# A two-layer hybrid decoder on eight cores: phases joined, w_ada moved into the attention, a third FFN buffer pair

## The chip, the cores and the metric

One Trainium2 chip, all 8 cores, each running the same program on its own part of the batch; nothing is exchanged between cores. Core c takes half a prompt (2048 of 4096 positions of prompt c // 2, plus 384 positions of the other half before it, since every layer looks back) and 16 of the 128 sample sequences. The metric is the device time of one launch, in microseconds, of the slowest core.

## The reference

Two layers. In each, with a conditioning vector c per sequence:

```
mod = silu(c) @ w_ada + b_ada                  # six vectors of 1024: sh_a sc_a g_a sh_f sc_f g_f
h = rmsnorm(x, g_attn) * (1 + sc_a) + sh_a
q, k, v, zu, zv = split(h @ w_in)              # 8x64 | 2x64 | 2x64 | 512 | 512
a = sliding-window attention, 128 wide, sinks, on rope(rmsnorm(q)), rope(rmsnorm(k)), v
vg = layernorm(gelu(zv)) in 4 groups of 128
s = gelu(zu) * (causal 128x128 mix of vg per group + b_s)
x = x + g_a * (concat(a, s) @ w_out)
h = rmsnorm(x, g_ffn) * (1 + sc_f) + sh_f
hu = h @ w_ffn_in                              # 2 x 2816 columns
conv = causal depthwise convolution of width 3 over positions
x = x + g_f * ((silu(gate) * up) @ w_ffn_out)
```

The outputs are x for prompts and samples, the last keys and values, the layer-normed v rows of the samples and the last two rows of hu. All inputs are float32; the matmuls run in bf16 with float32 sums.

## The kernel before, in words

x stays on the chip as XT, 128 features by 8 by 2560 positions in float32. Everything else lives in one overlay of the on-chip memory, OV, laid out three times: for the opening, for the attention and for the FFN. Since the layouts share memory, phase_over (L358) stands between them: each of the five engine programs drains, counts up and waits until all five have. There are five: after the opening, and after each attention and each FFN.

**Opening.** SP loads the whole of x in eight pieces by feature, then constants. GpSimd's queue loads layer 0's w_ada in four pieces of 12 column chunks, two buffers (L1024); such a DMA casts float32 to bf16 on its way. TensorE multiplies each with silu(c) (17 columns: one prompt, 16 samples), VectorE adds b_ada, and 16 small instructions (L784, L785) turn sc into (1 + sc) g.

**Attention.** Positions come in blocks of 128 and tiles of two blocks, ten tiles. layer_flow writes one list of steps by hand, and every engine walks through it and issues its own part of each step, waiting on the others by semaphores. Of the steps: sq, nrm, xr and h norm and modulate a tile (square, sum by a matmul with ones, VectorE L826 scales, ScalarE L638 modulates); zv and u are the gated branch's projections with gelu; lnst, lnr and xh are its layer norm (xh: VectorE subtracts and multiplies by group at L855, GpSimd multiplies by the gain at L1063); qkv projects q, k and v, ss, qn and rope norm and rotate them (rope on GpSimd, L1048 to L1056), tqk transposes; sc computes the scores of one kv head against both key blocks into two banks, ScalarE takes exp of both (L664), mask multiplies by 0 or 1 (L861), pv multiplies by v; z is the spatial mix; wo and xadd project out and add into XT. Work of the next tile is interleaved with that of this block. nrm, zv, u, tqk and wo share a ring of two PSUM banks: each waits until the consumer of the last but one is done (ring_free, L396).

Before it, w_in and w_out are loaded by GpSimd's queue, small tables by SP, and a setup (masked spatial weights, bias) is computed, on which xr of the first tile waits.

**FFN.** Three passes of two subs of 390 (layer 0) or 368 (layer 1) positions. The up-projection loops over 22 f; for each f and sub (index v = 2f + sub) two groups of 8 matmuls, gate and up, fill two PSUM banks. ScalarE evacuates each with the last tap of the convolution (L755), VectorE adds the other two (L987, L989), ScalarE takes silu (L760), GpSimd multiplies gate and up (L1109). conv has two buffers, so ScalarE waits at v for the product of v - 2, and TensorE for VectorE's v - 2:

```
e.wait_ge(*DVE_CONV.at((A.n, v - 2, half, 0)))   # L575, TensorE
e.wait_ge(*POOL_ACT.at((A.n, v - 2)))            # L740, ScalarE
```

w_ffn_in comes in five buffers, w_ffn_out in three, both through GpSimd's queue, issued between its products. In layer 0 each f begins with one chunk of layer 1's w_ada: TensorE waits for its DMA (L564), multiplies, and only then goes on; GpSimd issues the load of chunk ch + 2 after the product of f's second sub (L1094). The down-projection of a pass is 8 m by 2 subs by 22 matmuls (L594), with the next pass's norm between them.

L379 is a helper: all groups of 8 matmuls carry it.

Of the kernel before, what the change touches and what calls it, by code (L numbers as in the profile page):

```python
# [6 lines left out]
F32 = mybir.dt.float32  # L7
# [17 lines left out]
    ("w_ada0", [4 * 128, 8 * 1536]), ("w_ada1", [48 * 128, 8 * 128]), ("b_adaT", [128, 2 * 48]), ("g_attnT", [128, 16]), ("g_ffnT", [128, 16]),  # L25
# [60 lines left out]

def layer_flow(l):
# [16 lines left out]
    steps = [("sq", tiles[0], 0)] + modulate(tiles[0]) + [("sq", tiles[1], 0)] + gelus(tiles[0]) + modulate(tiles[1])  # L104
    for B in blks[0:2]:
        steps += [("qkv", B, 0), ("ss", B, 0), ("qn", B, 0), ("rope", B, 0)]
    steps += stats(tiles[0]) + [("xh", B, 0) for B in tiles[0].full] + [("tqk", blks[0], 0)]
    for i, B in enumerate(blks):
# [34 lines left out]
        steps += [("z", B, 0)] if attn else []  # L143
    for p in range(4):
        steps += [("wo", tiles[-1], p), ("xadd", tiles[-1], p)]
    return tiles, blks, steps
# [12 lines left out]
class Pass:  # L159


    def __init__(self, l, p, t0, widths, last):
# [6 lines left out]
                       (t0 + widths[0], self.subs[1].XW, 2 + widths[0], widths[1])]  # L169

# [13 lines left out]
def build_nc(values):  # L184
# [10 lines left out]
    with st:  # L195
# [1134 lines left out]
```

## Time and profile before

| | us |
|---|---|
| median of 3 timed runs | 2443.37 (2435.84 to 2472.12) |
| the profiled execution | 2430.53, its slowest core's span 2429.0 |
| spans of the 8 cores | 2412.3 to 2429.0, mean granted TensorE clock 0.898 to 0.903 |
| TensorE matmul, VectorE, ScalarE, GpSimd busy | 1776.7, 1230.2, 982.5, 609.9 |

The profile is of the slowest core. Busy time is read by engine and stretch; the clock is the share of 2.4 GHz that TensorE was granted; in the timeline the bracket tells how long the engine had been idle and what ended that. The stages of that core: opening to about 132 us, attention of layer 0 to 563, its FFN to 1411, attention of layer 1 to 1840, its FFN to the end.

### The profile page before, as it was taken

To read this page: it belongs to the slowest core of one execution; us is meant where nothing else is said; L and a number is where in the kernel's file an instruction comes from. 1 tells how busy PE (TensorE), PEld (TensorE's weight loads), DVE (VectorE), ACT (ScalarE), POOL (GpSimd) and SP (SyncE) were. 2 spreads that over 40 slices of the span, in tenths; PEclk is the share of its full clock that TensorE was granted. 3 is DMA by queue.
4 is the path that set the end of the run, shared out by engine and by line. 5 is a ranking of instruction groups with operands and counts; after the bars stand their busy time and mean duration, and the time that the engine had idled before them with its cause. 6 is when DMAs were issued, how large, how long until landed. Compare 5 with 4: busy or idle time off the path is not lost.

```text
span 2429.0 us, 32771 instructions; the slowest of 8 cores (2412.3 to 2429.0 us)
## 1 busy us (share of the span) xinstructions
PE 1776.7 (73%) x11671; PEld 1043.6 (43%) x11671; DVE 1230.2 (51%) x2419; ACT 982.5 (40%) x1792; POOL 609.9 (25%) x809
## 2 busy tenths in 40 slices
PE   0127787775666896668888936787766999999888
PEld 0114454543333453334544523454444555555445
DVE  0014665754444434444467314756644864864772
ACT  0025555534232422324246225555424553553650
POOL 0002322231222202222033102323221431430430
PEclk9997899987787897878999967998977999999999
DMA  9870000024534525345254360000023754764635
GB/s 206 177 131 1 1 1 1 1 27 77 98 69 78 89 50 99 70 76 89 46 105 79 73 123 1 1 1 1 1 27 64 132 101 105 132 101 104 117 59 120
DMA packets 54326, 172.19 MB, mean 71 GB/s; under 512 B 13968, under 2 KB 17044, under 8 KB 52376
## 3 DMA queue, kind: packets, MB, share of 16 engines
q0 software_dynamic: 43712, 142.86, 34.8%
q1 hardware_dynamic: 10456, 27.24, 3.5%
q8 instruction: 98, 1.61, 0.3%
q14 instruction: 60, 0.49, 0.1%
HBM read 301.42 MB, written 11.49 MB: 129 GB/s over the span
## 4 chain that ended last, share of the span: by engine, by line
PE 30%; DVE 22%; issue 21%; ACT 10%; POOL 7%; DMA 6%; SPq 3%; DVEq 0%; ACTq 0%; POOLq 0%
PE ps_pv L594 12%; PE ps_ring L379 9%; POOL sb_OV L1109 6%; DVE sb_OV L989 5%; DVE sb_OV L987 5%; PE ps_qkv L379 4%; ACT sb_OV L755 4%; PE ps_scores L379 4%; DVE sb_OV L855 3%; DMA sb_OV<-w_in 3%; SPq L1137 2%; DVE sb_OV L826 2%; DMA sb_OV<-w_ada 2%; ACT sb_OV L638 1%; DVE sb_OV L861 1%
## 5 line engine op out<-in xcount | busy, mean ns | idle before, releaser
L379 PE MATMUL ps_qkv<-sb_OV 128*128 128x370 bf16 (+4 forms) x2720 | 559.6, 367 | 49.9 <-DVE sb_OV L989 18.5
L1109 POOL TENSOR_TENSOR sb_OV<-sb_OV 128x368 bf16<-128x368 f32 (+2 forms) x264 | 260.0, 985 | 820.5 <-ACT sb_OV L760 715.1
L379 PE MATMUL ps_ring<-sb_OV 128*128 128x256 bf16 (+2 forms) x2216 | 328.4, 311 | 118.7 <-ACT sb_OV L638 52.2
L379 PEld LDWEIGHTS ps_qkv<-sb_OV 128*128 128x128 bf16 x2720 | 282.1, 108 | 308.6 <-issue 188.4
L379 PE MATMUL ps_scores<-sb_OV 128*128 128x370 bf16 (+2 forms) x2112 | 365.1, 326 | 22.3 <-DVE sb_OV L989 17.0
L755 ACT ACTIVATE sb_OV<-ps_qkv,sb_small 128x368 f32<-128x368 f32 (+2 forms) x264 | 167.7, 667 | 499.2 <-PE ps_qkv L379 397.5
L594 PE MATMUL ps_pv<-sb_OV 128*128 128x368 bf16 (+2 forms) x2112 | 344.4, 325 | 11.0 <-DVE sb_XT L965 7.3
L379 PEld LDWEIGHTS ps_ring<-sb_OV 128*128 128x128 bf16 x2216 | 219.6, 107 | 223.4 <-issue 184.7
L987 DVE SCALAR_TENSOR_TENSOR sb_OV<-ps_qkv,sb_small,sb_OV 128x368 f32<-128x368 f32 (+2 forms) x264 | 161.0, 610 | 238.6 <-ACT sb_OV L755 238.2
L379 PEld LDWEIGHTS ps_scores<-sb_OV 128*128 128x128 bf16 x2112 | 202.1, 98 | 180.9 <-issue 57.1
L594 PEld LDWEIGHTS ps_pv<-sb_OV 128*128 128x128 bf16 x2112 | 206.6, 98 | 146.6 <-issue 15.6
L379 PE MATMUL ps_ring<-sb_scT,sb_OV 128*128 128x17 bf16 x768 | 28.1, 175 | 297.1 <-DMA sb_OV<-w_ada 202.6
L755 ACT ACTIVATE sb_OV<-ps_scores,sb_small 128x368 f32<-128x368 f32 (+2 forms) x264 | 167.3, 666 | 108.2 <-POOL sb_OV L1109 101.2
L987 DVE SCALAR_TENSOR_TENSOR sb_OV<-ps_scores,sb_small,sb_OV 128x368 f32<-128x368 f32 (+2 forms) x264 | 160.6, 608 | 96.2 <-ACT sb_OV L755 95.9
L1048 POOL TENSOR_TENSOR sb_OV<-sb_OV 128x640 f32<-128x640 f32 (+1 forms) x39 | 63.5, 1628 | 541.0 <-DVE sb_OV L880 541.0
L861 DVE TENSOR_TENSOR sb_OV<-sb_OV,sb_msk 128x1024 bf16<-128x1024 bf16 x74 | 62.2, 841 | 213.4 <-ACT sb_OV L664 213.4
L989 DVE SCALAR_TENSOR_TENSOR sb_OV<-ps_qkv,sb_small,sb_OV 128x368 f32<-128x368 f32 (+2 forms) x264 | 161.7, 613 | 9.3
L989 DVE SCALAR_TENSOR_TENSOR sb_OV<-ps_scores,sb_small,sb_OV 128x368 f32<-128x368 f32 (+2 forms) x264 | 161.7, 613 | 9.3
L379 PEld LDWEIGHTS ps_ring<-sb_scT,sb_OV 128*128 128x128 bf16 x768 | 24.8, 102 | 313.6 <-issue 313.0
L965 DVE SCALAR_TENSOR_TENSOR sb_XT<-ps_pv,sb_MOD,sb_XT 128x368 f32<-128x368 f32 (+2 forms) x80 | 48.6, 611 | 178.7 <-PE ps_pv L594 178.5
L760 ACT ACTIVATE sb_OV<-sb_OV 128x368 f32<-128x368 f32 (+2 forms) x264 | 136.1, 515 | 1.6 <-DVE sb_OV L989 1.4
L638 ACT ACTIVATE sb_OV<-sb_OV,sb_MOD 128x256 bf16<-128x256 f32 (+1 forms) x152 | 81.2, 589 | 103.6 <-DVE sb_OV L826 103.5
(118 smaller groups left out, 1673.8 us busy)
## 6 DMA issues: line engine op xcount, KB each, us to landing
sb_OV<-w_ffn_in POOLq DMA_DIRECT2D x132, 512.0 KB, 6.1
sb_OV<-w_ffn_out POOLq DMA_DIRECT2D x48, 704.0 KB, 7.7
sb_OV<-w_ada POOLq DMA_DIRECT2D x4, 3072.0 KB, 39.4
sb_OV<-w_ada POOLq DMA_DIRECT2D x48, 256.0 KB, 3.8
sb_XT<-xT SPq DMA_DIRECT2D x8, 1280.0 KB, 52.5
sb_OV<-w_in POOLq DMA_DIRECT2D x8, 896.0 KB, 21.3
yT<-sb_XT SPq DMA_DIRECT2D x2, 2944.0 KB, 11.5
sb_OV<-w_out POOLq DMA_DIRECT2D x2, 2048.0 KB, 41.7
```

Of the source, the lines that this page charges most:

```text
L379: ins = e.matmul(out, a, b, start=i == 0, stop=i == len(pairs) - 1)
L594: ins = e.matmul(PS[4 + u % 2][:, 0:B.OW], WD[n % NWD][:, f, :], actT[:, f, o:o + B.OW], start=f == 0, stop=f == NF - 1)
L638: ins = e.activation(hA[T.par][:, k, 0:T.pw], tmp[arg % 2][:, c, 0:T.pw], AF.Identity, bias=MOD[l][:, k, 0:1], scale=MOD[l][:, 8 + k, 0:1])
L755: e.activation(conv[half][v % 2][:, 0:B.OW], ps[:, 2:B.N], AF.Identity, bias=conv_bT[:, l, j:j + 1], scale=conv_wT[:, l, 2, j:j + 1]).then ...
L760: e.activation(cg, cg, AF.Silu)._wait_ge(*DVE_CONV.at((A.n, w, 0, 0))).then_inc(*ACT_SILU.up((A.n, w)))
L855: ins = e.tensor_scalar(zg, zg, mv[:, B.b, g, 0:1], lnr[:, B.b, g:g + 1], ALU.subtract, ALU.mult)
L861: e.tensor_tensor(p, p, m, ALU.mult)._wait_ge(*ACT_P.at((B.n, arg))).then_inc(*DVE_MASK.up((B.n, arg)))
L965: e.scalar_tensor_tensor(xs, yb[:, 0:B.W], MOD[l][:, 40 + m, 0:1], xs, ALU.mult, ALU.add)._wait_ge(*PE_DOWN.at((A.n, u))).then_inc(*DVE_FX ...
L987: e.scalar_tensor_tensor(dst, ps[:, 1:B.N - 1], conv_wT[:, l, 1, j:j + 1], dst, ALU.mult, ALU.add)._wait_ge(*ACT_CONV.at((A.n, v, half))). ...
L989: e.scalar_tensor_tensor(dst, ps[:, 0:B.N - 2], conv_wT[:, l, 0, j:j + 1], dst, ALU.mult, ALU.add)._wait_ge(*DVE_CONV.at((A.n, v, half, 1) ...
L1048: e.tensor_tensor(qkn[:, c0:640], qkn[:, c0:640], gqk[:, c0:640], ALU.mult)._wait_ge(*DVE_QN.at(B.n)).then_inc(*POOL_ROPE.up((B.n, "g")))
L1109: e.tensor_tensor(actT[:, f, o:o + B.OW], conv[0][v % 2][:, 0:B.OW], conv[1][v % 2][:, 0:B.OW], ALU.mult)._wait_ge(*ACT_SILU.at((A.n, v))) ...
```

## The change

- **No phase barriers.** phase_over is gone. The overlays of attention and FFN are laid out so that weights of the one do not lie on late buffers of the other, and each first use of shared memory waits for the last use before it. Layer 1's w_in is loaded in three parts (by columns: zv, u, qkv) while layer 0's last down-projection runs, its tables too; w_out and the spatial weights after it. The norm and modulation of layer 1's first two tiles stand within that down-projection, those of each FFN's first pass within the last two blocks of its attention (steps fq, fn, fs), where the w_ffn_in loads are issued too.
- **w_ada in column pairs.** Both layers' w_ada is one input of 48 pairs of chunks. Eight pairs (sh and sc of layer 0) come first into eight buffers. The other 40 are steps "ada" in layer 0's list: four before the first block, then two or three in each block, with two buffers and a place in the PSUM ring. GpSimd waits at each for TensorE's product and issues the load after next. VectorE folds 1 + sc and g in as it evacuates (modulation).
- **x by tiles** of 256 positions: 0 and 1 first, 2 after w_in's u part has landed, the rest after its qkv part.
- **Three buffer pairs in the FFN**: conv and the PSUM bank pairs (0, 2, 6) rotate by three.
- **Scores by key block**: sc computes both kv heads against one key block, the two matmuls reading different halves of the 128 rows; exp and mask go by key block.
- **Layer norm on GpSimd**: xh is one small VectorE instruction for a tile (-mean * rstd) and four GpSimd tensor_scalar of 128 columns for a block ahead of the gain.

The core of the diff:

```diff
-    steps = [("sq", tiles[0], 0)] + modulate(tiles[0]) + [("sq", tiles[1], 0)] + gelus(tiles[0]) + modulate(tiles[1])
+    opening = [[("sq", tiles[i], 0)] + modulate(tiles[i]) for i in range(2)]
+    steps = gelus(tiles[0])
...
-    steps += stats(tiles[0]) + [("xh", B, 0) for B in tiles[0].full] + [("tqk", blks[0], 0)]
+    steps += stats(tiles[0]) + [("xh", B, 0) for B in tiles[0].full] + [("tqk", blks[0], 0)] + ada(4) + [("setup", None, 0)]
...
         steps += [("qkv", proj, 0)] if proj else []
+        steps += ada(1)
...
+        steps += [("fs", None, q)] if f is not None else []
         steps += [("xadd", before, p) for p in h2]
+        steps += ada(2 if i % 8 == 4 else 1)
...
+            def ada_pair(out, w):
+                for c in range(2):
+                    ins = group(out[:, c * 17:c * 17 + 17], [(w[:, k, c * 128:c * 128 + 128], scT[:, k, :]) for k in range(8)])
+                return ins
...
+                    elif kind == "ada":
+                        e.wait_ge(*WAP_IN[X % 2].at(X))
                         ring_free(kind, X, arg)
+                        ada_pair(bank_of(kind, X, arg)[:, 0:34], WAp[X % 2]).then_inc(*PE_MOD.up(X))
...
-                        if l == 0 and ch < 48:
-                            e.wait_ge(*WA_IN[ch % 2].at(ch))
-                            if ch >= 1:
-                                e.wait_ge(*DVE_MOD.at((1, ch - 1)))
-                            group(PS[7][:, 0:17], [(WA[ch % 2][:, k, :], scT[:, k, :]) for k in range(8)]).then_inc(*PE_MOD.up((1, ch)))
...
-                                if v >= 2:
-                                    e.wait_ge(*DVE_CONV.at((A.n, v - 2, half, 0)))
...
+                                if A.turn(v) >= 3:
+                                    e.wait_ge(*DVE_CONV.at((*A.before(v), half, 0)))
...
-                            if v >= 2:
-                                e.wait_ge(*POOL_ACT.at((A.n, v - 2)))
...
+                            if A.turn(v) >= 3:
+                                e.wait_ge(*POOL_ACT.at(A.before(v)))
...
+                    if kind == "ada":
+                        if X + 2 < 48:
+                            e.wait_ge(*PE_MOD.at(X))
+                            load_ada(X + 2)
...
+                        e.wait_ge(*DVE_LNB.at(B.T.n))
+                        for j in range(4):
+                            zg = g[:, 128 * j:128 * j + 128]
+                            ins = e.tensor_scalar(zg, zg, lnr[:, B.b, j:j + 1], lnb[:, B.b, j:j + 1], ALU.mult, ALU.add)
...
+            e.wait_ge(*INIT.at("ones"))
+            for i in range(2):
+                norm_x(plans[0][0][i])
+            e.wait_ge(*SILU_C.at(0))
+            for j in range(NPRE):
+                e.wait_ge(*WAF_IN[j].at(j))
+                o = 34 * (j % 4)
+                ada_pair(PS[0 if j < 4 else 2][:, o:o + 34], WAf[j]).then_inc(*PE_MOD.up(j))
...
+                    tables(0)
+                    e.wait_ge(*PE_MOD.at(NPRE - 1))
+                    spatial(0)
+                    e.wait_ge(*WINU_IN.at(0))
+                    load_x(2)
+                    e.wait_ge(*WINQ_IN.at(0))
+                    for i in range(3, 10):
+                        load_x(i)
```

## Rows read from the trace of the kernel before

**Rows 1.** From the page: the span, and busy time with its share by engine.

```profile
span 2429.0 us, 32771 instructions; the slowest of 8 cores (2412.3 to 2429.0 us)
...
PE 1776.7 (73%) x11671; PEld 1043.6 (43%) x11671; DVE 1230.2 (51%) x2419; ACT 982.5 (40%) x1792; POOL 609.9 (25%) x809
```

**Rows 2.** Busy us by stretch: from:to, length, engines, then clock, DMA share, GB/s.

```profile
80.60:165.50 84.90, 13.73 (x394) 11.71 (x394) 8.97 (x27) 11.33 (x15) 4.51 (x15) 1.00 0.86 143
...
337.21:374.98 37.77, 29.32 (x226) 18.79 (x227) 23.78 (x52) 20.78 (x36) 11.03 (x15) 0.95 0.00 1
...
563.00:585.00 22.00, 4.52 (x25) 2.02 (x26) 8.71 (x14) 17.52 (x22) 3.77 (x7) 0.73 0.90 154
...
585.00:828.40 243.40, 166.46 (x878) 85.17 (x875) 110.47 (x194) 75.51 (x130) 65.92 (x87) 0.79 0.43 76
...
828.40:890.10 61.70, 61.08 (x378) 36.10 (x376) 19.56 (x31) 20.54 (x27) 6.17 (x10) 1.00 0.51 85
...
890.10:1132.20 242.10, 165.59 (x874) 84.91 (x872) 110.83 (x195) 75.44 (x130) 65.77 (x87) 0.80 0.42 75
...
1197.80:1350.50 152.70, 126.95 (x728) 67.95 (x727) 103.26 (x175) 85.19 (x213) 53.19 (x63) 0.96 0.44 77
...
1411.00:1447.50 36.50, 2.91 (x11) 1.22 (x12) 7.78 (x25) 11.15 (x14) 3.44 (x13) 0.53 0.86 159
...
1840.00:1861.00 21.00, 5.28 (x17) 2.10 (x18) 8.35 (x13) 16.84 (x22) 2.64 (x5) 0.57 0.83 159
...
2047.00:2168.00 121.00, 114.60 (x693) 64.57 (x692) 97.44 (x169) 69.67 (x128) 51.63 (x64) 1.00 0.67 129
...
2235.00:2373.00 138.00, 116.69 (x705) 65.69 (x703) 100.06 (x173) 83.29 (x217) 52.98 (x64) 1.00 0.52 102
```

**Rows 3.** Timeline: start, us, engine, instructions, [idle before <-releaser]; the opening.

```profile
107.04 2.71 PE L379 MATMUL ps_ring<-sb_scT,sb_OV 128*128 128x17 bf16 x96 [20.37 <-DMA sb_OV<-w_ada]
...
126.51 2.71 PE L379 MATMUL ps_ring<-sb_scT,sb_OV 128*128 128x17 bf16 x96 [16.76 <-DMA sb_OV<-w_ada]
...
165.58 6.08 PE L379 MATMUL ps_ring<-sb_OV 128*128 128x512 bf16 x40 [22.64 <-DMA sb_OV<-w_in]
...
185.04 1.89 PE L379 MATMUL ps_ring<-sb_OV 128*128 128x512 bf16 x8
```

**Rows 4.** From the page, DMA issues: KB of one, median us to landing.

```profile
sb_OV<-w_ada POOLq DMA_DIRECT2D x4, 3072.0 KB, 39.4
...
sb_XT<-xT SPq DMA_DIRECT2D x8, 1280.0 KB, 52.5
```

**Rows 5.** Timeline, TensorE at the start of two f's, layer 0's up-projection.

```profile
603.78 0.36 PE L379 MATMUL ps_ring<-sb_scT,sb_OV 128*128 128x17 bf16 x8 [5.18 <-DMA sb_OV<-w_ada]
...
616.26 0.36 PE L379 MATMUL ps_ring<-sb_scT,sb_OV 128*128 128x17 bf16 x8 [5.10 <-DMA sb_OV<-w_ada]
```

**Rows 6.** Timeline, two groups of 392 columns with nothing awaited.

```profile
889.96 2.81 PE L379 MATMUL ps_qkv<-sb_OV 128*128 128x392 bf16 x16
...
892.61 2.82 PE L379 MATMUL ps_scores<-sb_OV 128*128 128x391 bf16 x16
```

**Rows 7.** Timeline, ScalarE's evacuation in layer 1's up-projection.

```profile
1878.46 1.21 ACT L755 ACTIVATE sb_OV<-ps_qkv,sb_small 128x368 f32<-128x368 f32 x2 [1.20 <-POOL sb_OV L1109]
```

**Rows 8.** Timeline, two groups of 370 columns with nothing awaited.

```profile
2048.34 2.67 PE L379 MATMUL ps_scores<-sb_OV 128*128 128x370 bf16 x16
...
2050.85 2.67 PE L379 MATMUL ps_qkv<-sb_OV 128*128 128x370 bf16 x16
```

**Rows 9.** Timeline, attention: two TensorE gaps, VectorE's layer norm, a small GpSimd instruction.

```profile
180.49 0.45 POOL L1048 TENSOR_TENSOR sb_OV<-sb_OV 128x128 f32<-128x128 f32 x1 [44.55 <-DVE sb_OV L880]
...
337.21 9.06 PE L379 MATMUL ps_ring<-sb_OV 128*128 128x512 bf16 x48 [3.88 <-ACT sb_OV L638]
...
357.92 5.08 DVE L855 TENSOR_SCALAR sb_OV<-sb_OV 128x128 f32<-128x128 f32 x8
...
367.02 0.64 PE L498 MATMUL ps_pv<-sb_OV 128*128 128x65 bf16 x16 [3.71 <-DVE sb_OV L861]
```

More of the change, by code:

```diff
@@ L143, in layer_flow @@
         steps += [("z", B, 0)] if attn else []
+    assert not pairs_left
     for p in range(4):
         steps += [("wo", tiles[-1], p), ("xadd", tiles[-1], p)]
-    return tiles, blks, steps
+    return tiles, blks, opening, steps
 class Sub:
@@ L261, in build_nc @@
-        rstd = ca.take([256], F32)
+        hA = [ca.take([8, 256], BF16) for _ in range(2)]
+        at_tmp = ca.raw(2 * 2 * 256 * 4)
+        tmp = [ca.view(at_tmp + 2048 * i, [2, 256], F32) for i in range(2)]
+        rstd = ca.take([256], F32)
+        qkn = ca.take([640], F32)
+        at_ra = ca.raw(640)
+        ra = ca.view(at_ra, [160], F32)
+        tmpx = ca.view(at_ra, [128], F32)
+        rt = ca.take([160], F32)
+        at_tables = ca.off
+        lng = ca.take([2, 512], F32)
+        gqk = ca.take([640], F32)
@@ L283, in build_nc @@
+        bias2 = ca.take([2, 512], BF16)
+        at_private = ca.off
+        vf32 = ca.take([128], F32)
         bst = ca.take([4, 6], F32)
@@ L427, in attention, with norm_ffn @@
+            def norm_ffn(A, q):
+                x0, w, c, pw = A.pieces[q]
+                group(PS[q][:, 0:w], [(ones[:], hF[:, k, c:c + w]) for k in range(8)], ACT_NORM.at((A.n, q, "sq"))).then_inc(*PE_NORM.up((A.n, q)))
+            def attention(l):
+                tiles, blks, opening, steps = plans[l]
                 for kind, X, arg in steps:
                     if kind == "nrm":
-                        T = X
+                        norm_x(X)
+                    elif kind == "setup":
+                        if l == 1:
+                            for half in range(2):
+                                e.wait_ge(*DVE_CONV.at(((0, 2), 2 * NF - 1, half, 0)))
+                        e.wait_ge(*DVE_WST.at((l, 1)))
+                        e.wait_ge(*POOL_ONES.at((l, "z1")))
+                        for var in range(2):
+                            ins = e.matmul(S[0:2, var, :], z1[:, 0:2], WsT[:, var, :, :], start=True, stop=True)
+                        ins.then_inc(*PE_BIAS.up(l))
+                    elif kind == "ada":
+                        e.wait_ge(*WAP_IN[X % 2].at(X))
@@ L1025, in _, with load_win, load_ada @@
-            e.wait_ge(*C2_IN.at("all"))
-            phase_over(e, 1)
-            def attention(l):
-                tiles, blks, steps = plans[l]
+            def load_win(l, part):
+                c0, c1, S = ((1280, 1792, WINZ_IN), (768, 1280, WINU_IN), (0, 768, WINQ_IN))[part]
+                src = I["w_in"][l * 128:(l + 1) * 128, :].rearrange("p (k c) -> p k c", k=8)
+                e.dma_start(out=WIN[:, :, c0:c1], in_=src[:, :, c0:c1]).then_inc(*S.up(l, 16))
+            def load_ada(j):
+                e.dma_start(out=WAp[j % 2][:, :, :], in_=I["w_ada"][j * 128:(j + 1) * 128, :].rearrange("p (k c) -> p k c", k=8)).then_inc(*WAP_IN[j % 2].up(j, 16))
@@ new lines, in _ @@
+            for j in range(NPRE):
+                e.dma_start(out=WAf[j][:, :, :], in_=I["w_ada"][j * 128:(j + 1) * 128, :].rearrange("p (k c) -> p k c", k=8)).then_inc(*WAF_IN[j].up(j, 16))
+            for part in range(3):
+                load_win(0, part)
+            e.dma_start(out=idb[:], in_=I["ident"][:, :]).then_inc(*IDB_IN.up(0, 16))
+            e.dma_start(out=msk[:, :, :, :], in_=I["masks"].rearrange("p (m b n) -> p m b n", m=3, b=2)).then_inc(*MSK_IN.up(0, 16))
+            for j in range(NPRE, NPRE + 2):
+                load_ada(j)
```

770 lines of the change are left out of this document (432 added, 338 removed).

## The prediction, made before the changed kernel ran

> **What bounds the kernel now.** I read the page's busy shares first [rows 1]: TensorE is busy 73% of 2429.0 us, VectorE 51%, and no engine fills the span. So I cut the span at the kernel's own stages and read busy time and granted clock stage by stage [rows 2]. Three things are to be seen.
>
> First, the opening and the three places where a phase ends are stretches without matmuls: the first useful projection starts at 165.58 us, released by the load of w_in, and the four w_ada pieces before it come 19.5 us apart, each awaited from the DMA [rows 3]. Between the phases 22.0, 36.5 and 21.0 us pass with 3 to 5 us of matmul [rows 2].
>
> Second, layer 0's FFN does the same work as layer 1's with columns 6% wider, yet its first two up-projections take 243.4 and 242.1 us against 121 us for nearly the same stretch in layer 1 [rows 2]. The timeline shows why: every f begins with the eight w_ada matmuls, TensorE has been idle 5.1 us for their DMA, and the f's are 12.5 us apart [rows 5]. It is a circle: the load of chunk ch+2 is issued by GpSimd behind the multiplication that ends f, TensorE waits for it, and all that follows waits for TensorE. With the waits the granted clock averages 0.79 and 0.80, between the levels of 1.2 and 2.4 GHz.
>
> Third, where no w_ada is awaited, ScalarE's first evacuation of a half pair is released by GpSimd 1.20 us late [rows 7], since conv has two buffers. Two groups of 16 matmuls then start 2.80 us apart (rows 2: 121.0 us for 43.2 of them), 3.13 us in the last pass with the samples. Unhindered they start 2.51 us apart at 370 columns [rows 8] and 2.65 us at 392 [rows 6].
>
> In the attention a pair of blocks takes 37.77 us with TensorE busy 29.32 [rows 2]. Two gaps stand out, 3.71 us for the mask, which stands on VectorE behind eight layer-norm instructions (5.08 us), and 3.88 us for the modulated x [rows 9].
>
> **The change part by part**, against the profiled execution's 2430.5 us (the median of the three timed runs is 2443.4, 0.5% more).
>
> 1. *w_ada out of layer 0's FFN, third buffer pair.* With three buffers ScalarE waits for a product that was begun one half earlier. Its work per half, 69.67/43.2 = 1.6 us or 83.29/44.1 = 1.9 us in the sample pass, then fits beside the matmuls, and so does VectorE's: 97.44 us over 43.2 halves is 2.26 us. GpSimd needs 51.63/43.2 = 1.2 us. So TensorE's pace is next: 44 halves by 2.65 = 116.6 us a pass. Pass 0 gives 243.4 - 117 = 126, pass 1 242.1 - 117 = 125, pass 2 152.7 - 117 = 36: **287 us**. Layer 1: 2.80 to 2.51 over 88 halves is 26, 3.13 to 2.51 over 44 is 27, less 1 for a cold start: **52 us**. VectorE is the next engine, 0.25 us behind, so the other bound is that it sets the pace with its waits: 0.15 us more a half over 264 halves, 40 us. I take TensorE's pace, as rows 6 and 8 are this loop unhindered. The down-projections, 61.7 us with TensorE busy 61.08, keep their length.
> A rule speaks against this sum. The row shows the FFN at a granted clock of 1.00, the 2.4 GHz level, over 121 us with TensorE 95% busy, while eight cores run this program [rows 2]. The Trainium skill, TensorE: Matmul & The Clock Gate, section "Seeing it yourself", says that a die with three cores in dense matmuls is held at 13/16 of that clock; by it the FFN's matmuls would take 23% longer, an estimate from that page. The trace of before disagrees with it.
>
> 2. *The opening.* Weights cast on the way come at 3 MB (as written) in 19.5 us [rows 3, 4], 6.5 us per MB. x (8 pieces, 10 MB) and the first two pieces had landed by 80.6 us [rows 2, 4], so x took about 40 us, 4 us per MB. Ahead of the first projection now stand 4 MB of w_ada pairs, 1 of w_in, 2 of x and 1.3 of tables and constants: 33 + 13 us, and with 3 us of start and 3 of modulation it begins near 52; u's part adds 7 and the qkv part with x tile 2 some 14, so block 0's q/k/v starts near 73 instead of 172, and the projection of 185.04 [rows 3] would start near 86. But four w_ada steps stand before it in TensorE's order, and the last two are loads that GpSimd issues only after both rotaries and the layer norm, behind w_out (2 MB). On the same engines x tiles 3 to 9 (7 MB) are moving. From 73 on that is 7 x 4 + 4 x 6.5 = 54 us: near 125. So the gain is 185 - 125 = **60 us**; bounds 99 (the queue of the weights is served first) and 45 (x in rows of 1 KB moves at half the rate, 13 us more).
>
> 3. *The ends of phases.* The FFN's first norm and modulation go into the last two blocks, where ScalarE and VectorE are mostly idle; they add 17.5 us of ScalarE work there [rows 2]. Of the gaps of 22.0 and 21.0 us I take 17 and 16; bounds 5 and 22 each. Before layer 1 the whole 36.5 us goes, as w_in is loaded under the last down-projection, and tile 1's modulation with it, which lay between projections too (some 6 us, from the 19.5 us between the first projection and tile 1's in rows 3, 6 of them of matmul), less two norms at 1.3 us and some stalls of the down-projection: **39 us**; bounds 25 and 44.
>
> 4. *Attention.* GpSimd takes the layer norm: VectorE loses eight instructions a tile, GpSimd gains eight. They do not show before; its 128x128 tensor_tensor took 0.45 us [rows 9], so at most 3.6 us on an engine busy 11.03 of 37.77, and none of it is awaited before the next tile. The mask moves up by 3.7 us, and what follows with it. Bounds: 0 (all of it comes back at the wait for the modulated x) and 7.6 us a tile (both gaps). I take 3.5 us over 9 tiles: **31 us** in each layer. Scores by key block put two matmuls on different halves of the rows; 0.2 us each at best, taken as nothing.
> VectorE's layer-norm instructions, 5.08 us for eight here, are longer while GpSimd works [rows 9]. The Trainium skill, SBUF — State Buffer, has GpSimd and some VectorE instructions exclude each other for their whole length; were all of GpSimd's new 3.6 us to come off VectorE, the tile would keep nothing of the 3.5.
>
> 5. *w_ada in layer 0's attention.* 40 pairs, 16 short matmuls each; 96 of them took 2.71 us [rows 3], so 0.45 us, 18 us in all on the path, and 40 small VectorE reads beside other work. On GpSimd each brings a wait for TensorE and a DMA issue; behind it stand the rotary and the layer norm, needed half a tile later. Loads have about 18 us from issue to need. Cost **18 us**, bounds 0 and 200 (each pair stalls TensorE for the 5.1 us of rows 5).
>
> Sum: 287 + 52 + 60 + 17 + 39 + 16 + 31 + 31 - 18 = 515. 2430.5 - 515 = 1915; with part of the median's 0.5%, **1920 us**.
>
> **The rivals.**
> - *VectorE sets the FFN's pace.* For: it is 90% as long as TensorE's half. Against: three buffers level out single waits. 1915 + 40 = 1955, up to 1987 if 2.80 stays in layer 1 and 0.15 is lost in layer 0. Chance 0.15.
> - *The opening and the attention give all.* 39 more from the opening, 4.1 more a tile over 18 tiles: 1915 - 39 - 74 = 1802. Chance 0.1.
> - *The phases' ends give nothing*, as the same chain stands in the last blocks: 72 back, 1987. Chance 0.04.
> - *The clock is held down where matmuls grow dense.* The FFN's matmuls are 132 halves each of 2.65 and 2.51 us and down-projections of 6 x 57 us: 1023 us at clock 1.00. At the 0.80 of rows 2 they would take 1279: 1915 + 256 = 2171. For: the up-projections of layer 0 do read 0.80. Against: there TensorE idles, and the stretch that is busiest reads 1.00. Chance 0.04. The rule of the Trainium skill's page on the clock gate, named in point 1, is this case.
> - *w_ada blocks the attention (the other side).* The place is TensorE's wait at each ada step, with GpSimd's in-order wait behind it, the circle of rows 5 moved to another stage. At 5.1 us a pair it gives 2115; slower than before it is from 515/40 = 13 us a pair, more than a whole f's cycle in rows 5. For: two buffers only, twice the bytes. Against: a block of 19 us has only two. Chance 0.03 at 5 us, 0.01 for slower.
> - The change doesn't do what it says: a wait in program order remains that keeps the old w_ada pace. Chance 0.01, about 2300.
>
> **The numbers.** The forecast has 0.62, its own range 1870 to 1975 from the bounds of points 2 to 4. For 8 in 10 I add most of the first two rivals: 1845 to 2000. A measurement of this kernel tells about 2% from no change, so faster, within and slower are 0.98, 0.01 and 0.01.
>
> **What would show it.** In the profile after: 2.65 and 2.5 us from one group of 16 matmuls to the next in all six up-projections at clock 1.00; no wait for w_ada in the FFN; TensorE's last wait of the opening is for w_ada, ending near 125 us; a tile of the attention near 34 us in layer 1 and 36 in layer 0; up-projection within 5 us of the last output projection. I would be wrong by most if the FFN's clock fell below 0.9, or if waits for w_ada recur through layer 0's attention.

## The result, and the profile after

The changed kernel takes 1953.2 us (median) against 2434.4 us of the kernel before: a ratio of 0.803, 95% interval 0.801 to 0.805. The forecast was 1920 with a range of 1845 to 2000. The sum of its terms was a gain of 515 us; between the two medians it is 481. In some executions the cores of one die are granted less clock and take longer; intervals and stages here are of executions, or of cores, without that.

The page's busy times, read first: TensorE is now busy 84% of a span of 1950.3 us (core 2), where it was 73% of 2429.0 [rows 1]. Busy time, share of the span, instructions:

```profile
PE 1637.9 (84%) x11616; PEld 1030.7 (53%) x11671; DVE 1146.8 (59%) x2264; ACT 995.7 (51%) x1792; POOL 701.1 (36%) x951
```

The stages of the changed kernel by window, with the columns of rows 2 (stretch, its length, busy us and instructions of TensorE, its weight loads, VectorE, ScalarE, GpSimd, then granted clock, DMA share, GB/s). In order: eight tiles of layer 0's attention, its end, first up-projection, second down-projection, last up-projection, last down-projection, eight tiles of layer 1's attention, its end, first up-projection of layer 1:

```profile
113.02:436.38 323.36, 241.47 (x2233) 162.71 (x2256) 165.04 (x409) 163.62 (x276) 145.14 (x210) 0.87 0.37 68
436.38:538.49 102.11, 63.04 (x517) 43.49 (x519) 38.65 (x95) 36.74 (x53) 22.30 (x32) 0.76 0.34 47
538.50:655.30 116.80, 116.80 (x705) 68.44 (x704) 108.51 (x179) 77.37 (x130) 55.12 (x66) 1.00 0.68 116
833.60:898.90 65.30, 62.42 (x371) 36.44 (x369) 23.13 (x47) 19.15 (x26) 5.35 (x9) 0.97 0.42 72
898.90:1015.90 117.00, 117.00 (x705) 68.75 (x704) 103.89 (x174) 88.16 (x216) 53.12 (x62) 1.00 0.59 96
1015.90:1084.90 69.00, 63.68 (x369) 36.97 (x368) 19.01 (x42) 17.68 (x29) 7.40 (x10) 0.95 0.78 135
1102.75:1369.48 266.73, 215.00 (x1691) 141.68 (x1714) 147.81 (x363) 155.68 (x269) 135.34 (x184) 0.90 0.01 2
1369.48:1437.73 68.25, 47.39 (x425) 34.63 (x426) 32.74 (x70) 30.54 (x44) 15.58 (x20) 0.80 0.41 61
1437.73:1548.02 110.29, 110.29 (x708) 68.89 (x705) 103.81 (x179) 74.87 (x130) 52.88 (x66) 1.00 0.71 122
```

Two things are to be seen. The up-projections run with no gap at clock 1.00, in both layers. And the same eight tiles take 323 us in layer 0 and 267 in layer 1 on this core.

Set beside the kernel before, stage by stage (starts of the same matmul groups in the timeline, median of the eight cores of each profiled execution; the forecast's terms shared out over the same stretches, 3.5 us of each layer's nine tiles falling into its end):

| stretch | before | after | measured | forecast |
|---|---|---|---|---|
| opening, to tile 1's projection (185.04 in rows 3) | 185.8 | 113.3 | -72.5 | -60 |
| eight tiles, layer 0 | 305.9 | 321.8 | +15.9 | -27.5 + 18 |
| from there to the first up-projection | 92.6 | 100.2 | +7.6 | -20.5 |
| FFN of layer 0 and the way to layer 1's tile 1 | 879.6 | 563.3 | -316.3 | -326 |
| eight tiles, layer 1 | 306.0 | 263.7 | -42.3 | -27.5 |
| from there to the first up-projection | 89.8 | 68.6 | -21.2 | -19.5 |
| FFN of layer 1, to its last matmul | 561.9 | 507.8 | -54.1 | -52 |
| sum | 2421.6 | 1938.7 | -482.9 | -515 |

The gain went missing in one place: layer 0's attention and its end, forecast 30 us shorter, came out 23.5 us longer. Other stages gave 21 us more than forecast.

In the FFN the timeline shows TensorE's own pace, 2.66 us from group to group in layer 0 and 2.51 in layer 1, as in rows 6 and 8:

```profile
538.32 2.82 PE L433 MATMUL ps_qkv<-sb_OV 128*128 128x392 bf16 x16
540.98 2.82 PE L433 MATMUL ps_scores<-sb_OV 128*128 128x392 bf16 x16
...
1440.23 2.67 PE L433 MATMUL ps_scores<-sb_OV 128*128 128x370 bf16 x16
1442.74 2.67 PE L433 MATMUL ps_ring<-sb_OV 128*128 128x370 bf16 x16
```

The opening ends in the way that was forecast, with TensorE waiting for a w_ada load that GpSimd issues behind its rotary and layer norm. It lands 11 us after its issue, and the projection starts at 113 us, where 125 was forecast:

```profile
94.69 1.15 POOL L1167 DMA_DIRECT2D sb_OV<-w_ada  x2
...
105.96 0.58 PE L433 MATMUL ps_ring<-sb_scT,sb_OV 128*128 128x17 bf16 x16 [15.85 <-DMA sb_OV<-w_ada]
109.26 0.58 PE L433 MATMUL ps_ring<-sb_scT,sb_OV 128*128 128x17 bf16 x16 [2.72 <-DMA sb_OV<-w_ada]
113.02 1.49 PE L433 MATMUL ps_ring<-sb_OV 128*128 128x512 bf16 x3 [0.33 <-issue]
```

At the end of layer 0's attention one wait is new. ScalarE stands 17.7 us at the FFN's norm (L765) and waits for the store of the last k, since the norm's buffer lies on that k. The exp of the scores is behind it, VectorE's mask behind that, and pv waits 18.4 us:

```profile
489.62 0.50 ACT L765 ACTIVATE sb_OV<-ps_qkv 128x392 f32<-128x392 f32 x1 [17.70 <-DMA ks<-sb_OV]
...
490.58 1.00 ACT L812 ACTIVATE sb_OV<-ps_scores 128x1024 bf16<-128x1024 f32 x1
...
492.46 1.04 PE L584 MATMUL ps_pv<-sb_OV 128*128 128x65 bf16 x16 [18.42 <-DVE sb_OV L986]
```

The list of DMA issues (engine, count, KB, median us to landing) has that store in layer 0, in company of kTc and w_ffn_in, and in layer 1, without them:

```profile
ks<-sb_OV SPq DMA_DIRECT2D x1, 64.0 KB, 10.7
...
ks<-sb_OV SPq DMA_DIRECT2D x1, 64.0 KB, 1.5
```

The last down-projection takes 69.0 us where the others take 61.5 and 65.3: the three parts of w_in stand between the w_ffn_out loads in GpSimd's queue, and TensorE waits for two of these:

```profile
1055.56 9.12 PE L671 MATMUL ps_pv<-sb_OV 128*128 128x389 bf16 x44 [2.37 <-DMA sb_OV<-w_ffn_out]
...
1068.46 6.80 PE L671 MATMUL ps_pv<-sb_OV 128*128 128x389 bf16 x30 [2.91 <-DMA sb_OV<-w_ffn_out]
```

### The profile page after: what moved, and what is told of

Same layout as the page of the kernel before. It is cut to its first block, busy times and chain, and to the rows that moved or that the text cites. A ratio compares the mean times of both kernels' runs of the same rounds, so it can differ in the third digit from the quotient of the medians.

```text
span 1950.3 us, 32802 instructions; the slowest of 8 cores (1934.4 to 1950.3 us)
## 1 busy us (share of the span) xinstructions
PE 1637.9 (84%) x11616; PEld 1030.7 (53%) x11671; DVE 1146.8 (59%) x2264; ACT 995.7 (51%) x1792; POOL 701.1 (36%) x951
## 4 chain that ended last, share of the span: by engine, by line
PE 70%; DVE 8%; ACT 7%; issue 6%; DMA 5%; POOL 2%; SPq 1%; DVEq 0%; ACTq 0%; POOLq 0%
PE ps_ring L433 24%; PE ps_qkv L433 16%; PE ps_pv L671 16%; PE ps_scores L433 12%; DVE sb_OV L922 2%; ACT sb_OV L732 2%; DMA sb_OV<-w_ada 1%; ACT sb_OV L812 1%; DMA sb_XT<-xT 1%; ACT sb_OV L776 1%; DMA sb_OV<-w_ffn_out 1%; ACT L812 1%; SPq L1293 1%; DVE sb_OV L968 1%; DVE sb_XT L1029 1%
## 5 line engine op out<-in xcount | busy, mean ns | idle before, releaser
L433 PE MATMUL ps_ring<-sb_OV 128*128 128x256 bf16 (+5 forms) x3605 | 570.5, 318 | 93.3 <-ACT sb_OV L732 41.9
L433 PEld LDWEIGHTS ps_ring<-sb_OV 128*128 128x128 bf16 x3624 | 359.9, 104 | 280.5 <-issue 151.6
L433 PE MATMUL ps_qkv<-sb_OV 128*128 128x370 bf16 (+4 forms) x1980 | 345.2, 328 | 11.9 <-issue 6.1
L433 PEld LDWEIGHTS ps_qkv<-sb_OV 128*128 128x128 bf16 x2016 | 196.0, 99 | 146.6 <-issue 22.2
L433 PE MATMUL ps_scores<-sb_OV 128*128 128x370 bf16 (+2 forms) x1408 | 241.5, 324 | 0.0
L433 PEld LDWEIGHTS ps_scores<-sb_OV 128*128 128x128 bf16 x1408 | 137.4, 98 | 89.8
L878 ACT ACTIVATE sb_OV<-ps_scores,sb_small 128x368 f32<-128x368 f32 (+2 forms) x176 | 117.0, 666 | 111.6 <-PE ps_scores L433 111.6
L878 ACT ACTIVATE sb_OV<-ps_ring,sb_small 128x368 f32<-128x368 f32 (+2 forms) x176 | 116.9, 666 | 101.9 <-PE ps_ring L433 101.9
L878 ACT ACTIVATE sb_OV<-ps_qkv,sb_small 128x368 f32<-128x368 f32 (+2 forms) x176 | 117.0, 666 | 82.6 <-PE ps_qkv L433 82.6
L1121 DVE SCALAR_TENSOR_TENSOR sb_OV<-ps_ring,sb_small,sb_OV 128x368 f32<-128x368 f32 (+2 forms) x176 | 107.4, 610 | 13.0 <-ACT sb_OV L878 9.9
L1121 DVE SCALAR_TENSOR_TENSOR sb_OV<-ps_scores,sb_small,sb_OV 128x368 f32<-128x368 f32 (+2 forms) x176 | 107.4, 610 | 12.9 <-ACT sb_OV L878 9.4
L1121 DVE SCALAR_TENSOR_TENSOR sb_OV<-ps_qkv,sb_small,sb_OV 128x368 f32<-128x368 f32 (+2 forms) x176 | 107.4, 610 | 9.5 <-ACT sb_OV L878 6.0
L1123 DVE SCALAR_TENSOR_TENSOR sb_OV<-ps_qkv,sb_small,sb_OV 128x368 f32<-128x368 f32 (+2 forms) x176 | 107.8, 612 | 6.2
L1123 DVE SCALAR_TENSOR_TENSOR sb_OV<-ps_ring,sb_small,sb_OV 128x368 f32<-128x368 f32 (+2 forms) x176 | 107.8, 612 | 6.2
## 6 DMA issues: line engine op xcount, KB each, us to landing
yT<-sb_XT SPq DMA_DIRECT2D x2, 2944.0 KB, 11.2
```

The source lines that it names most:

```text
L433: ins = e.matmul(out, a, b, start=i == 0, stop=i == len(pairs) - 1)
L878: e.activation(conv[half][A.turn(v) % NCV][:, 0:B.OW], ps[:, 2:B.N], AF.Identity, bias=conv_bT[:, l, j:j + 1], scale=conv_wT[:, l, 2, j:j ...
L1121: e.scalar_tensor_tensor(dst, ps[:, 1:B.N - 1], conv_wT[:, l, 1, j:j + 1], dst, ALU.mult, ALU.add)._wait_ge(*ACT_CONV.at((A.n, v, half))). ...
L1123: e.scalar_tensor_tensor(dst, ps[:, 0:B.N - 2], conv_wT[:, l, 0, j:j + 1], dst, ALU.mult, ALU.add)._wait_ge(*DVE_CONV.at((A.n, v, half, 1) ...
```

## Experiments

All start from the changed kernel. Stages are those of the table, from the profiled execution, median of the eight cores where no other cores are named. Ratios are to the kernel before on the same chip.

### What w_ada costs in the attention

**No w_ada there.** `pairs_left = []`, modulation values set to 0.5, the loads of pairs 8 and 9 dropped.

> Leaves out the 40 w_ada pairs of layer 0's attention, loads and multiplications (the modulation values are constants instead; time only). It gives the whole price of w_ada there. In the changed kernel the eight tiles of layer 0 between the projections at 113.02 and 436.38 us took 323.4 us, 40.4 a tile; layer 1's same stretch 266.7, 33.3 a tile. Theory (w_ada is the whole difference): 265 to 275 us for the eight tiles, and the opening ends 16 us or more earlier, since the wait of 15.85 us for a w_ada load goes; time near 1953 - 55 - 20 = 1878 us. Rival (layer 0's tiles are longer for other reasons, x loads and the cold start): the eight tiles stay over 300 us, time over 1915.

1874.5 us, ratio 0.771 (0.769 to 0.772), 79 us less. The eight tiles take 265.4 us instead of 321.8, the opening ends at 93.8 instead of 113.3, and all else stays within 4 us. So layer 0's longer tiles are w_ada and nothing else: 56 us for 34 pairs in these tiles, 1.7 us a pair, where 0.45 was forecast. On one core of each (core 2 with w_ada, core 4 without) TensorE is busy 241.5 and 212.7 us in these tiles and idle 81.9 and 52.3: half of the price is busy time, for short matmuls and for others at a lower clock (0.87 against 0.92), and half is waiting.

**No loads.** The pairs multiply the two chunks loaded first:

```diff
-                        if X + 2 < 48:
-                            e.wait_ge(*PE_MOD.at(X))
-                            load_ada(X + 2)
+                        pass
```

> The 40 pairs of layer 0's attention are multiplied and added as before, but always from the two chunks loaded first: no loads after them, and GpSimd's 40 waits for TensorE go with them (wrong values, time only). Theory A (the price is the order of work: VectorE's modulation waits for TensorE ahead of the mask, and the pairs take ring banks): the eight tiles of layer 0 stay at 305 us or more of 323.4; only the opening gains its 16 us; time 1925 to 1940. Theory B (the price is in the loads: DMA, descriptor writing on GpSimd, its waits): the eight tiles come near layer 1's 267 plus 40 x 0.45 = 18, so 285; time near 1900.

1933.3 us, 0.795 (0.794 to 0.797). The opening ends at 95.3, and the eight tiles take 321.6 us, no change at all. That is theory A's side: neither the DMAs nor GpSimd's waits and descriptor writing hold layer 0's tiles.

**One step later.**

```diff
-        steps += ada(1)
         steps += [("mask", B, 1), ("pv", B, 0)] if attn else []
+        steps += ada(1)
```

> The first w_ada step of each block stands behind mask(B, 1) and pv(B) instead of ahead of them, on all engines. Theory A (VectorE's modulation, waiting for TensorE's w_ada behind q/k/v, holds back the mask that pv needs, 1.1 to 2.8 us a block): the wait of pv for the mask is gone, the eight tiles of layer 0 take 295 to 305 us instead of 323.4, time 1925 to 1935. Theory B (loads) and theory C (the price is ring banks, which stay as many): no more than 5 us, 1948 to 1953.

The remedy of theory A, which was mine, gave nothing: a ratio of 0.804 (0.802 to 0.806), eight tiles 322.3 us (cores 0 to 3) against 322.2. The waits tell why. TensorE's waits from tile 1 to tile 9 (line, for whom: us in total, times, longest), first of the changed kernel:

```profile
PE ps_pv L584 <- DVE sb_OV L986: 19.1, 15, 1.9
PE ps_ring L433 <- ACT sb_OV L732: 16.9, 5, 4.1
PE ps_scores L567 <- ACT sb_OV L812: 11.6, 8, 3.4
PE ps_ring L433 <- DVE sb_XT L1029: 11.4, 7, 2.5
PE ps_ring L433 <- DVE sb_MOD L941: 7.4, 2, 7.3
PE ps_ring L433 <- DVE sb_MOD L939: 6.6, 2, 3.8
```

and with the step moved:

```profile
PE ps_ring L433 <- ACT sb_OV L732: 23.4, 7, 3.4
PE ps_ring L433 <- DVE sb_XT L1029: 13.3, 6, 6.4
...
PE ps_ring L433 <- DMA sb_OV<-w_ada: 7.5, 3, 3.3
PE ps_pv L606 <- DVE sb_OV L996: 7.2, 10, 1.8
...
PE ps_pv L584 <- DVE sb_OV L986: 2.7, 3, 1.9
```

The wait for the mask went from 19.1 to 2.7 us and that for VectorE's modulation with it; the modulated x, the normalized output (L996), the loads and the residual addition took their place. The wait at the mask was real, and its removal alone was worth nothing.

**Places in the ring without the work.** As "no w_ada there", but the pairs stay in the list by which the two ring banks alternate.

> As the kernel without the 40 pairs (time only: no w_ada loads, matmuls or modulations after the first eight), but the pairs keep their places in the order in which the two ring banks alternate, so each other user of the ring stands where it does in the changed kernel. Theory (a pair between the output projection and the norm turns the banks round: the norm's ones-matmul must then wait for the bank that VectorE's residual addition reads last, 1.47 us, and TensorE's clock falls behind that wait, 16 matmuls of 256 columns in 3.4 us instead of 1.9): a tile of layer 0 takes 35 to 36 us, between 32.2 without the pairs and 39.6 with them; time 1895 to 1905. Rival (the places cost nothing, the pairs' own work, modulation and waits do): 32 to 33 us a tile, 1872 to 1878.

Its two timed runs have a median of 1887.2 us, ratio 0.776 (0.771 to 0.781), against 1874.5 and 0.771 without the places. The intervals touch, so the reading rests on the stage: the eight tiles take 285.2 us against 265.4 (by core 283.5 to 287.1 against 263.8 to 267.9), and the places alone cost 20 us of the 56. One tile each, at the norm's ones-matmul and the projection after it: without w_ada,

```profile
274.25 1.05 PE L433 MATMUL ps_ring<-sb_OV,sb_ones 128*128 128x256 bf16 x8
...
275.76 1.91 PE L433 MATMUL ps_ring<-sb_OV 128*128 128x256 bf16 x16
```

with the places alone,

```profile
285.29 1.19 PE L433 MATMUL ps_ring<-sb_OV,sb_ones 128*128 128x256 bf16 x8 [1.45 <-DVE sb_XT L1027]
...
286.95 3.12 PE L433 MATMUL ps_ring<-sb_OV 128*128 128x256 bf16 x16
```

and the changed kernel:

```profile
331.44 1.03 PE L433 MATMUL ps_ring<-sb_OV,sb_ones 128*128 128x256 bf16 x8 [1.47 <-DVE sb_XT L1029]
...
332.91 3.37 PE L433 MATMUL ps_ring<-sb_OV 128*128 128x256 bf16 x16
```

A pair between wo and nrm turns the banks round: the norm needs the bank that the residual addition, late in VectorE's order, reads last. It waits 1.5 us, and the 16 matmuls behind that wait take 3.4 us instead of 1.9 at a lower granted clock (0.56 from 332.9 to 336.3 us; 0.89 over this tile of the changed kernel, 0.96 over the one without w_ada). Over the eight tiles the clock is 0.87 with the places alone (core 6) and 0.92 without (core 4), and 15.5 of the 20.6 us between these two cores are TensorE's busy time.

**Both steps moved, the second to tqk.**

```diff
         steps += [("tqk", blks[i + 1], 0)] if i + 1 < len(blks) else []
+        steps += ada(2 if i % 8 == 4 else 1)
...
-        steps += ada(2 if i % 8 == 4 else 1)
```

> The full kernel with both w_ada steps of a block moved: one behind pv, one behind the transposition of q and k (tqk) and ahead of the second output projection. Then no modulation stands ahead of a mask, and the norm's ring bank is the one that VectorE's modulation has read early, not the one of the residual addition. Theory (mask and ring bank together are the price): a tile of layer 0 near 35 us instead of 40, no wait of the norm for the residual addition, time 1910 to 1925. Rival (what is lost at one wait comes back at the next, as when only the first step was moved): 39 to 40 us a tile, 1948 to 1955.

The rival came true: 0.808 (0.805 to 0.812), and the eight tiles take 322.2 us against 321.4 (cores 4 to 7 of both). The norm hardly waits any more (L1029 1.8 us in all on core 5). Now the output projection waits for its bank until ScalarE has copied q and k, 16.6 us in 10 waits, and TensorE waits 11.8 us for the loads. On core 6 the tiles with two pairs a block were up to 2.8 us shorter (the best 36.8 us, from 305.2 to 342.0, against 39.6), the two with a block of three pairs 0.4 and 1.3 us longer (44.6 us from 342.0 to 386.6, against 43.3).

### The end of the attention

**The FFN's norm behind pv.** The step fn moves from before mask(B, 1) to behind pv.

> The norm of the FFN's first pieces (fn: its ones-matmul, Ln and Exp) stands behind mask(B, 1) and pv(B) in the last two blocks, instead of ahead of exp of the scores. Theory (ScalarE waits there for the store of ks, 17.7 us, with the exp of the scores behind it, and pv then waits 18.4 us for the mask): from the projection at 436.38 us to the FFN's first up-projection 85 to 90 us instead of 102.1; layer 1 gains 0 to 4; time 1934 to 1942. Rival (the norm is itself on the path, so its wait only moves): 98 to 103 us, time 1950 to 1955.

1945.6 us, 0.800 (0.799 to 0.802). From tile 9 to the first up-projection it takes 92.8 us instead of 100.2; the forecast was 85 to 90. pv's wait is 2.8 us, but ScalarE's copy of q and k (L838) now stands behind the norm, and the sample block's scores wait for it:

```profile
491.31 0.61 PE L562 MATMUL ps_scores<-sb_OV 64*128 64x32 bf16 x32 [8.01 <-ACT sb_OV L838]
```

**The store first.** kv (kTc, vc) moves behind rope of the last block, and GpSimd waits there for the store before it issues them and the five w_ffn_in loads:

```diff
+                        e.wait_ge(*OUT_K.at(last.n))
```

> GpSimd loads the caches kTc and vc and the first five pieces of w_ffn_in only when the store of the last k has landed; before, they were issued around it, and that store of 64 KB took 10.7 us in layer 0 (1.5 us in layer 1). Theory (ScalarE's 17.7 us of waiting at the FFN's norm ends with this landing, so the store's company on the DMA engines costs some 9 us): store 1.5 to 2.5 us, wait of pv for the mask 18.4 down to 7 to 10 us, first up-projection of layer 0 8 to 10 us earlier; layer 1 unchanged or 1 to 3 us later; time 1943 to 1948. Rival (the cache loads then come late for the sample block's scores): no gain, 1950 to 1956.

By stage it came out as forecast, the gain at 11.2 us a little above the 8 to 10: on cores 4 to 7 the end takes 89.3 us instead of 100.5, and layer 1's stays (69.6 against 68.4). The store lands in 1.5 us. pv's wait and the one for kTc (core 6):

```profile
479.06 1.04 PE L584 MATMUL ps_pv<-sb_OV 128*128 128x65 bf16 x16 [7.37 <-DVE sb_OV L986]
...
486.49 0.57 PE L562 MATMUL ps_scores<-sb_OV 64*128 64x32 bf16 x32 [1.21 <-DMA sb_OV<-kTc]
```

The median of the whole kernel, 1958.9 us, is set by the other four cores, whose FFN took longer, and decides nothing about 10 us.

### The opening

**Two pairs ahead of block 0 instead of four**, the others as third pairs in blocks 8 and 16.

> Two w_ada pairs instead of four ahead of layer 0's first block, the other two at blocks 8 and 16. Theory (the wait of 15.85 us for the tenth pair, whose load GpSimd issues behind two rotaries and the layer norm, is the last one of the opening): the projection of 113.02 us starts at 94 to 98 us; the two moved pairs cost 2 us each in the attention; time 1937 to 1942. Rival (x tiles and w_out are needed next and are as late): it starts at 108 us or later, time 1950 or more.

By stage the theory holds: on cores 4 to 7 tile 1's projection starts at 92.3 us instead of 113.7, the eight tiles are 5 us longer with one pair more, and the first up-projection starts 16.7 us earlier. The median, 1953.4 us (ratio 0.798 to 0.807), shows no gain, as the other four cores set it.

### The parts that gained

**The changed kernel again**, on the chip of the three below.

> The changed kernel itself, on the chip of the runs beside it: 1953 us, ratio 0.803 to the kernel before; it is what the other three are compared with.

1948.1 us, 0.803 (0.802 to 0.805).

**Two conv buffer pairs.** `NCV = 2`, and ScalarE waits for the product of v - 2.

> Two conv buffer pairs instead of three; everything else as in the changed kernel, its three pairs of banks too. Theory (the third buffer sets ScalarE free of GpSimd's product and gives all of layer 1's FFN gain): layer 1's FFN from 507.8 us back to some 560, up-projections at 2.80 and in the last pass 3.13 us a group; layer 0, where w_ada is out of the loop, 2.95 us a group in two passes and some 3.3 in the last, 13 + 13 + 28 us more; time near 1953 + 52 + 54 = 2060 us. Rival (w_ada was all that held it, or the third pair of banks does it): 1953 to 1975.

2058.3 us, 0.851 (0.847 to 0.855), 110 us more. Layer 1's FFN takes 565.4 us, and the way from the first up-projection of layer 0 to layer 1's tile 1 takes 614.6 us instead of 563.8, 51 more. In layer 1:

```profile
1529.24 1.21 ACT L878 ACTIVATE sb_OV<-ps_ring,sb_small 128x368 f32<-128x368 f32 x2 [1.19 <-POOL sb_OV L1261]
```

```profile
1528.52 2.67 PE L433 MATMUL ps_scores<-sb_OV 128*128 128x370 bf16 x16
1531.32 2.67 PE L433 MATMUL ps_ring<-sb_OV 128*128 128x370 bf16 x16
```

Groups are 2.80 us apart again and ScalarE waits 1.19 us for GpSimd, the wait of rows 7. So without the third conv buffer nothing of layer 1's gain is left (565.4 us against 561.9 before), and 51 us of layer 0's go. Layer 0 gained 288 us from the start of the first to the end of the last up-projection (765.5 from 585.0 to 1350.5 us before, 477.4 from 538.5 to 1015.9 now). With two conv buffers that stretch takes 521, so 44 us are the third conv buffer's and the other 244, by difference, are w_ada out of the loop. The third pair of banks by itself gives nothing in layer 1; whether the third conv buffer would do as much with two pairs of banks was not run.

**The layer norm's scaling back on VectorE.**

> The layer norm's scaling (four instructions of 128x128 a block) is back on VectorE in the same step; GpSimd keeps the gain multiplication. Theory (moving it gave the attention's 3.5 to 4.3 us a tile, the mask being no longer behind it): tiles of layer 1 near 37 us instead of 33.2, of layer 0 near 43.5; 31 us more in each layer, time near 2010 us. Rival (the place of the mask and the scores by key block gave it, or nothing is behind these instructions any more): 1953 to 1965.

1982.6 us, 0.818 (0.817 to 0.819), 34 us more, and in the tiles nearly all of it is in layer 1: its eight tiles take 299.7 us instead of 263.5, 4.5 a tile, those of layer 0 325.9 instead of 321.6. The wait for the mask, in layer 1 with the scaling on VectorE (tiles 3 to 9):

```profile
PE ps_pv L584 <- DVE sb_OV L992: 26.1, 6, 5.1
```

and in the changed kernel (tiles 2 to 9):

```profile
PE ps_pv L584 <- DVE sb_OV L986: 0.9, 1, 0.9
```

In layer 0 these instructions on VectorE cost 4 us and not 36. There pv waits for the mask anyway, 19.1 us in the changed kernel; that this is the reason is argued and not shown, as no run had the scaling on VectorE without w_ada.

No run puts back the phase barriers, the old opening or w_ada in the FFN by itself: what these three gave is read from the stages and not from an experiment.

### All remedies together

```diff
-... ("tqk", blks[0], 0)] + ada(4) + [("setup", None, 0)]
+... ("tqk", blks[0], 0)] + ada(2) + [("setup", None, 0)]
...
         steps += [("mask", B, 1), ("pv", B, 0)] if attn else []
+        steps += ada(3 if i % 8 == 4 else 2)
+        steps += [("fn", None, q)] if f is not None else []
```

with the store first, and no ada elsewhere.

> Together: both w_ada steps of a block behind pv and ahead of tqk, so that no modulation stands ahead of a mask and the bank parity of all others is as without w_ada; two pairs before the first block instead of four; kTc, vc and w_ffn_in loaded behind the store of the last k; the FFN's norm behind pv. From stages of single cores: first-block start 21 us earlier, less 3 for two blocks with a third pair; eight tiles of layer 0 at 35 to 37 us instead of 40, 25 to 30 us; end of layer 0's attention 86 to 90 us instead of 101, so 12; sum 55 to 60 us, time 1893 to 1900. Rival (each wait is taken over by the next, as when one w_ada step was moved): 1925 to 1935.

1928.3 us, 0.795 (0.793 to 0.796) against 0.803 (0.802 to 0.805) beside it: 1% faster than the changed kernel, the intervals apart, and the fastest of all complete kernels here. Opening and end give about what they promised (94.0 against 112.6 us, 86.9 against 99.5). The eight tiles do not: 329.5 us against 321.6 with the same 34 pairs, as the two taken out of the opening stand behind them. It is the rival's time, by the rival's mechanism. TensorE's waits in these tiles (core 5):

```profile
PE ps_ring L432 <- ACT sb_OV L731: 32.1, 7, 4.8
PE ps_ring L432 <- DMA sb_OV<-w_ada: 14.8, 4, 5.6
...
PE ps_pv L605 <- DVE sb_OV L995: 8.1, 12, 1.5
PE ps_ring L432 <- DVE sb_XT L1028: 2.0, 5, 0.5
...
PE ps_pv L583 <- DVE sb_OV L985: 1.2, 1, 1.2
```

The waits for the mask and the residual addition are nearly gone (1.2 and 2.0 us). In their place TensorE waits 14.8 us for loads of w_ada, since two or three pairs are multiplied at once and the next loads start late, and 32.1 us for the modulated x, longer than in any kernel above.

## Why the prediction was right, and where it was not

**Point 1, the FFN**, right to a few us: all six up-projections run at TensorE's pace (116.8, 117.0 and 110.3 us; 116.6 and 110.4 by 44 halves), at clock 1.00, with VectorE 89 to 94% busy. Rows 6 and 8, the same loop unhindered, were the right rows. The rivals of VectorE's pace and of the clock are out in the executions compared here; the clock of another is in the last section. The run with two conv buffers shares the gain out between the two causes that the term named together.

**Point 2, the opening**: mechanism as told, 72.5 instead of 60 us. The term of 54 us for seven x tiles and four MB of weights from 73 us on was too long: the loads that decide were issued at 94.7 and had landed at 106 and 109, so 33 to 36 us after 73.

**Point 3, the phases' ends**: layer 1's gave 21.2 for 19.5. The way into layer 1, with FFN 0, gave 316 for 326; the last down-projection's stalls for w_ffn_out were named and sized too small. Layer 0's end failed: -20.5 forecast, +7.6 measured. I had costed the moved norm by ScalarE's busy time, 17.5 us in idle engines, and not by what it waits for. It waits for a store, with the exp behind it. That is not the whole miss of 28 us: with the norm moved and the store first, the end is 12.6 us shorter (86.9 against 99.5), and the rest stays open. The sign named beforehand, the up-projection within 5 us of the last output projection, was met (538.32 against 538.22 us on core 2), and says nothing of how late both come.

**Point 4, the attention**: right in kind and low in size for layer 1, 5.3 us a tile against 3.5; 4.5 of them are the layer norm's. GpSimd's share was called at most 3.6 us a tile from rows 9; four of the eight new instructions took 1.74 us and the other four 3.11, and it did not matter. In layer 0 the layer norm on GpSimd is worth 4 us in all (the run with it on VectorE). Without w_ada layer 0's tiles are as short as layer 1's, so this term and the next can't be read apart there: if the scaling is worth layer 1's 36 us where no w_ada stands, 32 of the next point's 56 us are this gain lost, an estimate from the two runs.

**Point 5, w_ada**: the failed step. 18 us were forecast for 40 pairs, 15 of them for the 34 in these tiles; 56 were measured there by leaving them out, and 20 more in the opening. The 0.45 us of matmuls a pair was right (34 pairs, some 15 us; the places in the ring cost 20 more). The sum missed what else a step takes: a place in the ring, which decides whose consumer the others wait for; a place in VectorE's order ahead of the mask; and the lower clock behind an added wait (0.87 over these tiles, 0.92 without w_ada). The rival "w_ada blocks the attention" had the sign right for this stage, but not its mechanism: TensorE waited 1.8 us in all for these loads. Its price was also added up wrongly: 1915 + 200 is 2115, but the 1915 holds the 18 already, which gives 2097. The remaining 21 us are not split up by these runs: each rearrangement traded one wait for another. What they do show is that the loads are not the cause in the changed kernel, and become one when the pairs are bunched.

So the forecast hit its range because the largest term rested on rows of the same loop unhindered, while two smaller terms, for steps put into an order that has no slack, had the wrong sign together. That the total is only 33 us off is in part luck: layer 0's attention and its end came out 53.5 us worse than forecast and the other stages 21 us better.

## What to carry to other kernels

Price a step put into an order written by hand by what it occupies, not by how long it works: its place in the ring of buffers, what it makes the next user wait for, and what stands behind its wait on each engine. A norm or a modulation moved into idle time brings its buffer's last reader along; look for a store among those. And a wait taken out of a balanced loop is worth only the time until the next wait ends, so read the length of the stage and not that of the wait; here four orders of the same 34 pairs took 322 to 330 us.

## What the runs showed of the hardware

- A store of 64 KB took 10.7 us beside 512 KB loads of kTc, vc and w_ffn_in, and 1.5 us without them.
- VectorE and GpSimd lengthen each other. GpSimd's four instructions of the layer norm took 1.74 and 3.11 us within one tile, and two of VectorE's scalings of x 2.62 us in the changed kernel against 1.37 without w_ada. Point 4 of the prediction said this of VectorE's layer norm; rows 9 do not show it, but their trace does: 0.33 us for one instruction where GpSimd was idle, 0.67 in the median beside it.

```profile
335.31 1.74 POOL L1245 TENSOR_SCALAR sb_OV<-sb_OV 128x128 f32<-128x128 f32 x4
...
338.39 3.11 POOL L1245 TENSOR_SCALAR sb_OV<-sb_OV 128x128 f32<-128x128 f32 x4
...
344.67 2.62 DVE L922 TENSOR_TENSOR sb_OV<-sb_XT,sb_OV 128x512 f32<-128x512 f32 x2
```

```profile
284.57 1.37 DVE L924 TENSOR_TENSOR sb_OV<-sb_XT,sb_OV 128x512 f32<-128x512 f32 x2
```

The Trainium skill, SBUF — State Buffer, section "SBUF: two separate sides", says that a VectorE instruction with two inputs in SBUF and a GpSimd instruction that reads SBUF exclude each other for the whole instruction; L922 is of that kind, and the trace agrees as far as both are longer where they overlap. In layer 0's eight tiles the 32 scalings take 32 to 37 us by core in the changed kernel and 26 without w_ada, so 6 to 11 us more. That is a candidate for part of the 21 us left open; with the places in the ring alone it is already 31 to 33 us, and no run tested it by itself.

- TensorE stood at the granted clock of 1.00, the 2.4 GHz level, for 110.29 us without a gap on eight busy cores. By the rule of the Trainium skill, TensorE: Matmul & The Clock Gate, section "Seeing it yourself", 13/16 of it would have been granted; this trace disagrees. The profiled execution of "One step later" agrees with it on cores 4 and 5: the same up-projection, layer 1's first, is granted 0.81, which is 13/16, and takes 133.40 us (core 4). No run here shows what decides between the two.

```profile
1427.25:1560.65 133.40, 133.40 (x706) 76.47 (x704) 105.28 (x179) 75.43 (x130) 53.25 (x66) 0.81 0.58 101
```
